# Mixture-of-experts block before an attention block: a constant product before each product of the first gather, the gather by token tiles, and three moves behind the experts

**Trace summary.** How to read it: one execution, slowest core, us unless ns; L and a number is a source line. 1 busy time by engine, 2 the same in 40 slices (tenths; PEclk the granted TensorE clock), 3 DMA queues, 4 the chain that set the end, 5 groups by cost and what they waited for, 6 DMA issues and landing times.

```text
span 1428.2 us, 19708 instructions
## 1 busy us (share of the span) xinstructions
PE 1099.0 (77%) x8358; PEld 634.4 (44%) x8358; DVE 375.5 (26%) x756; ACT 306.2 (21%) x457; POOL 308.0 (22%) x216
## 2 busy tenths in 40 slices
PE   7999997556756766677565676676678999999998
PEld 7998742111311211211121121131125988999997
DVE  6686521000100001001010010000104857453333
ACT  5753210000000000000000000000004736453443
POOL 6896000000000000000000000000003785286561
PEclk9999989878778788877898887878899999999999
DMA  8513999999999999999999999999999833575540
GB/s 287 185 34 127 397 379 427 429 427 427 429 429 427 429 429 428 429 429 429 429 428 429 429 427 429 429 427 429 429 427 320 211 119 91 169 253 181 177 148 30
DMA packets 95288, 478.06 MB, mean 335 GB/s; under 512 B 11098, under 2 KB 64217, under 8 KB 70393
## 3 DMA queue, kind: packets, MB, share of 16 engines
q1 hardware_dynamic: 94528, 476.30, 83.0%
q10 hardware_dynamic: 697, 0.84, 0.2%
HBM read 475.88 MB, written 1.25 MB: 334 GB/s over the span
## 4 chain that ended last, share of the span: by engine, by line
DMA 56%; PE 40%; DVE 2%; ACT 1%; issue 1%; POOL 0%; SPq 0%; DVEq 0%; ACTq 0%
PE bank L1320 20%; DMA ring<-in_expert_w_down 20%; DMA ring<-in_expert_w_gate 18%; DMA ring<-in_expert_w_up 18%; PE bank L1023 4%; PE bank L2115 4%; PE bank L1045 2%; PE bank L410 1%; PE bank L427 1%; PE bank L1060 1%; PE bank L423 1%; PE bank L887 0%; PE bank L1495 0%; DMA cst<-in_shape_consts 0%; PE bank L1514 0%
## 5 line engine op out<-in xcount | busy, mean ns | idle before, releaser
L1023 PE MATMUL bank<-ring,work 128*32 128x512 f32 x2000 | 308.1, 750 | 198.9 <-DMA ring<-in_expert_w_up 120.2
L1023 PEld LDWEIGHTS bank<-ring,work 128*32 128x32 f32 x2000 | 60.9, 124 | 434.4 <-DMA ring<-in_expert_w_up 197.5
L1294 POOL TENSOR_TENSOR slot_r<-ring,slot_r 128x512 fp32r<-128x512 f32 (+1 forms) x123 | 227.7, 1881 | 103.7 <-ACT slot_r L1266 103.7
L1303 POOL TENSOR_TENSOR slot_r<-ring,slot_r 128x512 fp32r<-128x512 f32 x16 | 21.9, 1392 | 959.9 <-ACT slot_r L1272 959.9
L1045 PE MATMUL bank<-ring,work 128*32 128x512 f32 x1024 | 154.4, 738 | 83.8 <-DMA ring<-in_expert_w_down 79.6
L1320 PE MATMUL bank<-slot_r 128*128 128x256 f32 (+2 forms) x1080 | 159.2, 287 | 2.5 <-DVE tokm_r L2477 2.0
L1320 PEld LDWEIGHTS bank<-slot_r 128*128 128x128 f32 (+1 forms) x1080 | 144.2, 191 | 6.3 <-issue 5.0
L1097 DVE TENSOR_TENSOR work<-work,bank 128x512 f32<-128x512 f32 x16 | 11.0, 688 | 488.8 <-PE bank L1023 488.8
L1320 PE MATMUL bank<-work_r,slot_r 128*128 128x256 f32 x704 | 129.1, 283 | 0.2 <-DVE chan_r L1836 0.2
L1107 DVE SCALAR_TENSOR_TENSOR hres<-bank,work,hres 128x512 f32<-128x512 f32 x64 | 48.1, 751 | 272.9 <-PE bank L1060 269.7
L1266 ACT ACTIVATE slot_r<-ring 128x2048 fp32r<-128x2048 f32 x62 | 116.7, 1904 | 3.4 <-DMA ring<-in_w_in 3.4
(11 more groups left out here) (417 smaller groups left out, 1063.1 us busy)
## 6 DMA issues: line engine op xcount, KB each, us to landing
ring<-in_expert_w_down SPq DMA_DIRECT2D x64, 2048.0 KB, 35.8
ring<-in_expert_w_gate SPq DMA_DIRECT2D x63, 2048.0 KB, 35.7
ring<-in_expert_w_up SPq DMA_DIRECT2D x62, 2048.0 KB, 35.8
ring<-in_w_in SPq DMA_DIRECT2D x23, 1024.0 KB, 8.0
ring<-in_w_ffn_gate SPq DMA_DIRECT2D x11, 1024.0 KB, 5.7
ring<-in_w_ffn_up SPq DMA_DIRECT2D x11, 1024.0 KB, 5.4
ring<-in_w_ffn_down SPq DMA_DIRECT2D x11, 1024.0 KB, 4.9
ring<-in_w_out SPq DMA_DIRECT2D x8, 1024.0 KB, 5.1
```

Source lines behind the costliest of these rows:

```text
L1023: ins = pe.matmul(bank[b][32 * j:32 * j + 32, :], xg[:, 2 * s + kk, a * CAP:(a + 1) * CAP], w_[kk][:, j * W5:(j + 1) * W5], start=(s == 0 ...
L1294: ins = eng.tensor_tensor(ring_r[s][:, a:a + step], ring[:, s, a:a + step], ring_r[s][:, a + UNIT:a + UNIT + step].bitcast(F32), ALU.subtract)
L1303: ins = eng.tensor_tensor(ring_r[s][:, at:at + q], ring[:, s, at:at + q], ring_r[s][:, at + UNIT:at + UNIT + q].bitcast(F32), ALU.subtract)
```

**Timings so far.**

| | before |
|---|---|
| median of three runs | 1426.72 us (1425.33 to 1428.73) |
| the profiled execution, its own time | 1429.95 us |
| its span | 1428.2 us |
| TensorE busy, products | 1099.0 us (77%) |
| VectorE, ScalarE, GpSimd busy | 375.5, 306.2, 308.0 us |
| moved by DMA | 478.06 MB, mean 335 GB/s |
| chain of work that ended last | DMA 56%, TensorE 40% |
| the gather of the first pair (L887), with its four constant products | 179.77 to 187.38 us |
| one constant product (L832) at 180.42, idle of TensorE before the gather | 0.29, 0.46 us |
| granted clock 178 to 180, 182 to 190, 192 to 194 us | 1.00, 0.50, 1.00 |
| first and second 64 products of the first expert (L1023) | 188.76 to 197.09, 197.41 to 204.46 us |
| expert loads issued | last of the routing 170.60, next 192.01 us |
| VectorE's copy of the values (L926) | 0.42 us |
| low half of the small weight, second tile times final gain, its squares (L1845, L1848, L1849) | from 1094.37: 1.58, 3.75, 1.14 us |
| ScalarE's squares (L1666), then roots (L1670) | from 1100.88, from 1103.32 us |
| low half of the first finished token tile (L1997) | 0.68 us |

**Reference program.**

```python
def _expert_choice_ffn(xn, router_w, w_gate, w_up, w_down):
    B, T, D = xn.shape
    cap = EC_CAPACITY * T // N_EXPERTS                      # 32 of 256 tokens, 16 experts
    probs = jax.nn.softmax(jnp.einsum('btd,de->bte', xn, router_w).astype(jnp.float32), axis=-1)
    gate, idx = lax.top_k(jnp.swapaxes(probs, 1, 2), cap)
    bidx = jnp.arange(B)[:, None, None]
    xg = xn[bidx, idx]
    h = jax.nn.silu(jnp.einsum('becd,edf->becf', xg, w_gate)) * jnp.einsum('becd,edf->becf', xg, w_up)
    y = jnp.einsum('becf,efd->becd', h, w_down) * gate[..., None].astype(xn.dtype)
    return jnp.zeros_like(xn).at[bidx, idx].add(y)
```

**Change tried.** In the gather of the first pair, all eight chunks of the first token tile now come before those of the second; it waits for the selection of each tile by itself; and a constant product stands before each of its 16 products, where one stood before each pair of products of an odd chunk, four in all (the diff's `if among`). The values' copy out of PSUM ahead of the search for the largest goes, and the first round of the search reads PSUM. Behind the experts, the squares of h times the final gain have buffers of their own and wait for less; VectorE makes the second tile's product with the final gain before the low half of a small weight; and in the attention the low half of the first finished token tile, and a split of an FFN weight, come behind the last unit's scaling.

```diff
--- before.py
+++ after.py
@@ -863,7 +863,6 @@
 
             keep_busy_short(pe, 2)
             pe.wait_ge(S.act_chain, 3)
-            pe.wait_ge(S.sel_ready, 1)
             gather(pe, 0, True)
             keep_busy_short(pe, 3)
 
@@ -880,12 +879,14 @@
 
         def gather(pe, pair, among=False):
 
-            for k in range(DK):
-                if among and k % 2:
+            for t, k in [(t, k) for t in range(TT) for k in range(DK)] if among else [(t, k) for k in range(DK) for t in range(TT)]:
+                if among and k == 0:
+                    pe.wait_ge(S.sel_ready, t + 1)
+                if among:
                     keep_busy_short(pe, 1)
-                for t in range(TT):
-                    ins = pe.matmul(bank[XB][:, k * PAIR * CAP:(k + 1) * PAIR * CAP], pair_rows(hres if among else tokm, t, k),
-                                    sel[:, t, bass.ds(pair * (PAIR * CAP), PAIR * CAP)], start=(t == 0), stop=(t == TT - 1))
+                ins = pe.matmul(bank[XB][:, k * PAIR * CAP:(k + 1) * PAIR * CAP], pair_rows(hres if among else tokm, t, k),
+                                sel[:, t, bass.ds(pair * (PAIR * CAP), PAIR * CAP)],
+                                start=(t + k == 0 if among else t == 0), stop=(t == TT - 1), skip_group_check=among)
             ins.then_inc(S.gather_out, 1)
 
         def route_act(act):
@@ -923,11 +924,11 @@
             link(dve.reciprocal(lsum, lsum))
             dve.tensor_tensor(probs, lexp, bc(lsum, [P, TT, E]), ALU.mult).then_inc(S.prob_ready, 1)
             dve.wait_ge(S.route_out, ROUTED["probT"])
-            link(dve.tensor_copy(probT, bank[3][0:E, 0:T]))
 
             for n in range(CAP // 8):
-                link(dve.max(eight, probT))
-                link(dve.match_replace(probT, eight, probT, -1.0))
+                from_ = probT if n else bank[3][0:E, 0:T]
+                link(dve.max(eight, from_))
+                link(dve.match_replace(probT, eight, from_, -1.0))
             link(dve.tensor_scalar(taken, probT, 0.0, None, ALU.is_lt))
             link(dve.tensor_tensor_scan(places, ones[0:E, 0:1].to_broadcast([E, T]), taken, CAP + 1.0, ALU.mult, ALU.subtract))
             dve.tensor_tensor(places, places, taken, ALU.mult).then_inc(S.spread_ready, 1)
@@ -938,7 +939,7 @@
                 for e in range(PAIR):
                     ins = dve.tensor_scalar(sel[:, t, e * CAP:(e + 1) * CAP], const("iota")[:, 1:CAP + 1], place[:, t, e:e + 1],
                                             rs[:, t:t + 1], ALU.is_equal, ALU.mult)
-            ins.then_inc(S.sel_ready, 1)
+                ins.then_inc(S.sel_ready, 1)
             for at in (slice(PAIR, E),):
                 for t in range(TT):
                     n = at.stop - at.start
@@ -1657,13 +1658,12 @@
             act.wait_ge(S.scat_added, 4 * E - 1)
             act.activation(squares2, hres[:, 0], ACT.Square, accum_out=ss[:, 0:1]).then_inc(S.root_ready, 1)
             for t in range(TT):
-                act.wait_ge(S.root_ready, ROOT["h2"] + 2)
                 if t == 0:
                     act.wait_ge(S.hn_ready, 1)
                 else:
                     act.wait_ge(S.sumsq_ready, SUMSQ["h2"] + 1)
-                    act.wait_ge(S.act_chain, 5)
-                act.activation(squares2, tokm[:, t], ACT.Square, accum_out=ss2[:, t:t + 1]).then_inc(S.act_chain, 1)
+                act.activation(work0[:, (3 + 2 * t) * W5:(5 + 2 * t) * W5], tokm[:, t], ACT.Square, accum_out=ss2[:, t:t + 1])\
+                    .then_inc(S.act_chain, 1)
             act.wait_ge(S.act_chain, 6)
             act.wait_ge(S.sumsq_ready, SUMSQ["h2"] + 2)
             for t in range(TT):
@@ -1841,11 +1841,11 @@
         def second_dve(dve, link):
 
             lower_parts(dve, "x2", "norm_mix_2", X2B, xh2, xl2)
-            dve.wait_ge(S.act_chain, 4)
-            dve.tensor_tensor(kgw_lo, kgw_w, kgw_hi.bitcast(F32), ALU.subtract).then_inc(S.chan_ready, 1)
             dve.wait_ge(S.small_in, 48)
             dve.wait_ge(S.scat_added, 4 * E)
             dve.tensor_tensor(tokm[:, 1], hres[:, 1], nf_bc, ALU.mult).then_inc(S.sumsq_ready, 1)
+            dve.wait_ge(S.act_chain, 4)
+            dve.tensor_tensor(kgw_lo, kgw_w, kgw_hi.bitcast(F32), ALU.subtract).then_inc(S.chan_ready, 1)
             dve.tensor_tensor_reduce(work0[:, 0:D], hres[:, 1], hres[:, 1], 1.0, 0.0, ALU.mult, ALU.add, ss[:, 1:2])\
                 .then_inc(S.root_ready, 1)
             dve.wait_ge(S.root_ready, ROOT["h2"] + 2)
@@ -2004,14 +2004,12 @@
                     split_low(dve, SECOND_FIRST + 15, True)
                 if u == 8:
                     split_low(dve, SECOND_FIRST + 16, True)
-                if u == 12:
-                    split_low(dve, FF_FIRST, True)
-                if u == 14:
-                    attention_lower(1)
             scaled_rows(14)
             scaled_rows(15)
+            attention_lower(1)
+            split_low(dve, FF_FIRST, True)
+            attention_lower(0)
             split_low(dve, FF_FIRST + 1, True)
-            attention_lower(0)
             for t in (1, 0):
                 for half in range(2):
                     dve.wait_ge(S.mix_out, 5 + 2 * (1 - t) + half + 1)
```

**After the run.** The edit hardly moved the run time (-0.21%).

| | before | changed |
|---|---|---|
| median of 21 runs each | 1428.73 us (1425.16 to 1432.10) | 1425.35 us (1423.89 to 1430.00) |
| the profiled execution, its own time | 1429.95 us | 1424.69 us |
| its span | 1428.2 us | 1422.9 us |

The ratio is 0.9979, with a 95% interval of 0.9972 to 0.9986: 2.0 to 4.0 us faster. The kernel before has 21 runs here and its median is 2.0 us above that of the first three (1426.72), from which the prediction counted. The single runs of both kernels spread over 6 to 7 us; of the changed one, all but one lie between 1423.9 and 1427.0.

The account below looks back on a forecast made before the run. The prediction took the expert-weight stream at some 430 GB/s for nearly all the time, with one hole near 190 us. Savings of 1.7 + 1.8 + 1.0 = 4.5 us gave 1422.3 us, range 1419.8 to 1427.6.

Parts of the forecast that it names:

- 1.7 us from the first gather: First gather: full clock and an earlier start free the first expert piece near 190.3 us, 1.7 us sooner.
- That the clock would hold with sixteen constant products: First gather: TensorE's granted clock expected to hold; 16 pairs cost 8.8 us at full clock, ending near 187.8.
- The reason given: First gather: clock holds since the 0.46 us idle ahead of it goes and constant products fill half of it.
- That a shift of the first expert load moves the end one to one: Expert weight stream: transfers run dry near 190 us until the load at 192.01, so shifting it moves the end equally.
- The 1.8 us at the roots: Behind the experts: roots move from 1103.32 to about 1101.1; about 1.8 of TensorE's 3.1 us wait goes.
- The 1.0 us in the attention: Attention: TensorE's longest wait for a scaled row, 1.0 us, goes as the 0.68 us subtraction ahead moves back.
- The stated rival: First gather: clock falls as before, twelve added constant products cost 6.4 us more, about 1429.5 us; no separate chance given.

Follow-up runs that it names:

- the routing part alone: Kernel before plus only the gather by token tiles with sixteen constant products, tile-wise selection and no copy before the search; old code behind the experts: 1429.13 us, 0.9999.
- third trace of the kernel before: Kernel before, no edit, a third execution traced; clock fell in the first gather, 21.80 us to the next load: single time 1430.96 us.
- the routing part's second trace: Kernel before with only the routing part of the change, unedited and executed once more for its trace; clock held, 19.05 us to the next load: single time 1427.47 us.
- second trace of the kernel before: Kernel before, no edit, executed once more for its trace; clock held in the first gather, 17.23 us, and fell behind the experts: single time 1429.89 us.

**Why the prediction was right in the direction and wrong on the first gather.**

The prediction said 4.5 us faster, 1422.3 us; measured were 1425.35 us and a ratio of 0.9979 (0.9972 to 0.9986), 2.0 to 4.0 us. (From the median of 1426.72 us the sum gives 1422.2.) Of the 3 us between forecast and measured time, 2.0 lie in the kernel before, whose median of 21 runs is 1428.73 us; the rest is a gain that was forecast too high. The main cause of the measured gain is the work behind the experts: with the moves there alone, and the old gather, the kernel's ratio was 0.9972 (0.9962 to 0.9982), while with the routing part alone it was 0.9999 (0.9989 to 1.0009).

In what follows, the stream is the time from the first of the two loads that the router's logits release to the last expert's scatter products, and the tail is the rest. Constant products are products whose result nobody reads.

**The step that failed: 1.7 us from the first gather, because the clock falls there in the kernel before.** The profile before shows TensorE's granted clock fall from 1.00 to 0.50 near 181 us and stay there for some 10 us, and the prediction took this for what every execution pays. It is not. Of five traces with the old gather it fell in two and held in three, two of these of the kernel before itself. Three of the traces of the kernel before come from one chip, and among them it fell once and held twice. Where it fell, 21.8 us passed from the first of those two loads to the next load behind them; where it held, 17.2. With the sixteen constant products it was 19.1 us in all three traces, at full clock. So the new gather saves 2.7 us in an execution whose clock would have fallen and costs 1.8 us in one whose clock would have held; in the stream that is 2.3 us less and 1.1 us more. On the average of these few traces 0.25 us is left, and the timed 0.9999 agrees. This average is not proved: the two traced executions of the routing part alone are some 2.1 us shorter in stream and tail than the four of the kernel before, though the timed medians are equal, and only falls behind the experts that none of its traces shows would explain that. What makes the clock fall in one execution and not in the next stays open. The Trainium skill, "TensorE: Matmul & The Clock Gate", Part 1, calls the number of products that run at the low clock after a start "run-variable", because the stretch that is watched does not begin with the kernel. That is said of the rise of the clock; two falls in five executions of the same gather are of the same kind, and no run here shows their cause.

**That the clock would hold with sixteen constant products** came out, in four traces of four. A pair of constant product and product took 0.46 us, less than the 0.55 us forecast, so that the gather ended at 185.83 and not 187.8. The forecast took 0.28 us for a gather product (two instructions) from eight gather instructions in 1.12 us, "before the fall"; but they ran from 180.71 to 181.83, and with a granted clock of 1.00 from 180 to 181 and 0.58 from 181 to 182 the fall came near 181.2, in their midst, and not near 181.6. At full clock eight take 0.88 us. The reason given, that the 0.46 us of idle time ahead of the gather go and constant products fill half of the gather, was not shown. The old gather had this idle time and only four constant products in all its five traces, and the clock held in three. With four constant products, all in the second half, and the same sooner start the clock held too, the next load came 16.38 us after the first of the two, and the kernel was at 0.9962 (0.9948 to 0.9976); of this kernel there are one trace and six timed runs, within 1.7 us of each other. Twelve constant products at full clock cost 2.68 us of TensorE's time on this path.

**That a shift of the first expert load moves the end one to one** held on one side only. With the load 2.59 us later (twelve more constant products behind the gather) the stream became 2.62 us longer. With it 2.68 us sooner, by twelve constant products less, the stream became only 1.43 us shorter. In the changed kernel the transfers still drop to 291 GB/s near 191 us, with the sooner load they stay at 403 GB/s or more from 182 to 196 us, which leaves nothing to win there. Each side is one trace, and two traces of the same code differ by 0.6 us in the stream.

**The 1.8 us at the roots** measured 1.4 us between the two profiles: from the start of the last expert's scatter to the instructions that spread the roots 17.93 us before and 16.56 after; another 0.3 us went in those instructions (0.71 and 0.44 us). VectorE's second product with the final gain moved ahead of the small weight's low half, which then took 3.12 us in place of 1.58, and TensorE waited 1.5 us for it. Both lengths follow GpSimd. In the profile before, a product of GpSimd ended at 1095.46 and VectorE's low half at 1095.95; in the changed kernel GpSimd's splits ended at 1096.52 and the low half at 1097.01, in each 0.49 us later. VectorE's product with the final gain ended 1.1 us after a GpSimd instruction in both. The Trainium skill's page "SBUF — State Buffer", section "Who interferes with whom", states that VectorE and GpSimd share one pair of ports, and that where a VectorE instruction with two inputs in SBUF meets a GpSimd instruction that reads there, the one that holds the pair blocks the other for its whole instruction. These four ends agree with it. By this reading the low half waits for whatever GpSimd runs beside it, and the move let it meet two splits of 2.51 us in all.

**The 1.0 us in the attention** came out: from the end of the instructions that spread the roots to the end of the attention's units it was 116.39 us before and 115.35 after, with TensorE's wait for a scaled row down from 1.1 to 0.2 us.

**What the prediction did not have** is a second fall of the clock, behind the experts. While TensorE waits some 3 us for the roots, its clock falls in some executions (two of six with the old code there), and the instructions that spread the roots and the 48 products behind them then take 2.6 us more. With the wait cut to 1.5 us it fell in none of four. On the average of the traces this raises the gain of the moves behind the experts from 2.7 us, as the first two profiles have it, to about 3.6 us; the timed ratio of 0.9972 means 4.0 us (2.6 to 5.4), which does not quite rule out 2.7. That the shorter wait is what keeps the clock up is argued from four traces against six, not proved by a run that changed the wait alone.

So the sum was 1.7 + 1.8 + 1.0; what the executions average is about 0.3 from the gather, 1.7 at the roots, 1.0 in the attention and 0.9 from the fall that no longer comes, 3.9 us, at the upper end of the timed interval. The stated rival, that the clock falls all the same and twelve constant products at half clock cost 6.4 us, was seen in no trace.

**What to carry to other kernels.**

A fall of the clock in one profile is one draw. Before it is priced, look at the same stage in two or three more executions (a kernel that differs elsewhere will do), and price the remedy against both: constant products cost TensorE their length in every execution (2.68 us for twelve here) and pay at most in those that would have fallen. Where the work behind a stage is a stream of transfers, moving its first load pays only until the transfers no longer run dry (here the last 0.85 us sooner brought 0.2). And a wait of TensorE costs more than its length when the clock falls in it (2.6 us more here for a wait of 3.1 us), so cutting it may pay more than one profile says. Where VectorE and GpSimd both read SBUF, look at when GpSimd's instruction ends before pricing a VectorE instruction by its length in the profile.

**What the runs showed of the hardware that was not expected.**

- The same instructions at the same place held the full clock (2.4 GHz) in three executions and fell to half (1.2 GHz) in two. Before the fall TensorE had been busy for 1.19 of 2.0 us in one falling trace (178 to 180 us) and for 1.46 in the other, and for 1.46, 1.29 and 1.43 us in the three that held: its busy time does not tell them apart. The second and third trace of the kernel before are alike in the next window too, 1.54 of 2.0 us busy in 180 to 182, and the clock held in the second and fell near 182.1 in the third.
- In the gather the half clock lasted some 10 us in both falling traces, although the windows show TensorE busy without a gap, and it ended 2.6 and 2.7 us behind the start of the experts' products. Behind the experts it came 2.1 and 2.4 us into TensorE's idle time and lasted some 7 us in both.
- Each of the four traced executions of the kernel before had exactly one of the two falls, two had it in the gather and two behind the experts, and all four times lie between 1429.24 and 1430.96 us. Whether the two are tied by the 3.4 us by which a held gather brings the later stage forward stays open: both traces of the routing part alone, and the one of the moves behind the experts alone, have neither, and the routing part's second trace reached the stage behind the experts at 1083.65 us with the same 3.1 us wait, as the second trace of the kernel before did at 1083.48, where the clock fell.
